# Second mixer: first attention scores moved ahead of short products, compression weights listed apart, compressed scores with the keys as weights

### What is the reference?

```python
def hybrid_mixer(x, w_in, ...):
    proj = x @ w_in                       # 256 x 1024 by 1024 x 2200
    u, q, kc, vc, ks, vs, kw, vw, g = jnp.split(proj, cuts, axis=-1)
    y_pool = pool_mixer(u, pool_w, pool_scale)            # 4 causal windows, then 4 products of 64 x 64
    k_cmp = compress(heads(kc), cmp_pos_k, cmp_k_w1, cmp_k_w2)   # 15 blocks of 32 rows: gelu(flat @ w1) @ w2
    v_cmp = compress(heads(vc), cmp_pos_v, cmp_v_w1, cmp_v_w2)
    gates = jax.nn.sigmoid(g + b_gate)
    y_nsa = nsa_mixer(...)   # per head: gated sum of softmax over 15 compressed keys, and of two
                             # causal softmaxes over 256 keys (8 heads of 96, 2 key groups)
    return jnp.concatenate([y_pool, y_nsa], axis=-1) @ w_out
```

### What was edited?

The list of weight tiles puts the compression weights of the keys ahead of the fourth chunk and those of the values behind it, and loads the sixth chunk as one tile instead of two. The compression products follow this order. The compressed scores take the keys (padded with zeros to 32 columns) as weights, one head in each strip of 32 PSUM partitions; ScalarE copies them, and TensorE turns them in the middle of the sixth chunk's second row tile. The scores of the first attention step follow the last projection, and those of the second follow them; the pool windows and the turns of the compressed weights stand behind the second step's scores, the pool products and the compressed output behind the third step's. Their code stands in functions of its own with other banks, and the emptying on ScalarE and VectorE moves to the matching steps. The core of the diff:

```diff
@@ -3589,14 +3590,18 @@
             for k in range(2):
                 src = a["w_in_2"][l][k * 512:(k + 1) * 512, c0:c0 + width].rearrange("(k p) n -> p k n", p=P)
                 self.slots.append((src, P, 4 * width))
-        for c0, width in self.CHUNKS2[0:4]:
-            columns(c0, width)
-        for w in (a["cmp_k_w1_2"][l], a["cmp_v_w1_2"][l]):
+        def compress(w):
             for j in range(2):
                 src = w[j * 16 * HD:(j + 1) * 16 * HD].rearrange("(l d) n -> d l n", d=HD)
                 self.slots.append((src, HD, 16 * HD))
-        for c0, width in self.CHUNKS2[4:6]:
+        for c0, width in self.CHUNKS2[0:3]:
             columns(c0, width)
+        compress(a["cmp_k_w1_2"][l])
+        columns(*self.CHUNKS2[3])
+        compress(a["cmp_v_w1_2"][l])
+        columns(*self.CHUNKS2[4])
+        c0, width = self.CHUNKS2[5]
+        self.slots.append((a["w_in_2"][l][:, c0:c0 + width].rearrange("(k p) n -> p k n", p=P), P, KT * width))
         for s in range(2):
             self.load_rows_of(a["w_out_2"][l], KT, 512, s * 512)
 
@@ -3631,15 +3636,30 @@
         T.engine.wait_ge(self.sem(f"slot{slot}_loaded"), T.due(f"slot{slot}_loaded", 16))
         return slot
 
-    def project2(self, T, slots, width, t, bank):
+    def project2(self, T, slots, width, t, bank, halfway=None):
 
         T.engine.wait_ge(*T.freed(bank))
+        per = KT // len(slots)
         for k in range(KT):
-            if (t, k) in ((0, 0), (1, 4)):
+            if (t, k) == (0, 0) or (t, k) == (1, per):
                 T.first = True
-            w = self.ring[:, slots[k // 4], 0:4 * width].rearrange("p (k n) -> p k n", n=width)
-            ins = self.mm(T, self.ps[:, bank, 0:width], self.hT[:, k, t * P:(t + 1) * P], w[:, k % 4, :],
+            if k == 4 and halfway:
+                halfway()
+            w = self.ring[:, slots[k // per], 0:per * width].rearrange("p (k n) -> p k n", n=width)
+            ins = self.mm(T, self.ps[:, bank, 0:width], self.hT[:, k, t * P:(t + 1) * P], w[:, k % per, :],
                           k == 0, k == KT - 1)
+        return ins
+
+    def compress2(self, T, c):
+
+        for j in range(2):
+            slot = self.tile_begins(T)
+            w = self.ring[0:HD, slot, 0:16 * HD].rearrange("p (l n) -> p l n", l=16)
+            for i in range(16):
+                n = 16 * j + i
+                o = 32 * (i % 4)
+                ins = self.mm(T, self.ps[o:o + 32, 6, c * HD:(c + 1) * HD], self.blocks[:, c, :, n], w[:, i, :],
+                              n < 4, n >= CMP_L - 4)
         return ins
 
     def project2_both(self, T, chunk, bank):
@@ -3687,21 +3707,14 @@
         self.rows_drained2(T, 2)
         self.turn_blocks2(T, 0, 4, "vector")
         self.turn_blocks2(T, 2, 5, "scalar")
+        e.wait_ge(self.sem("blocks_ready"), T.due("blocks_ready"))
+        e.wait_ge(*T.freed(6))
+        self.compress2(T, 0)
         self.project2_both(T, 3, 2)
         self.rows_drained2(T, 0)
         self.turn_blocks2(T, 4, 4, "vector")
         self.turn_blocks2(T, 6, 5, "scalar")
-        e.wait_ge(self.sem("blocks_ready"), T.due("blocks_ready"))
-        e.wait_ge(*T.freed(6))
-        for c in range(2):
-            for j in range(2):
-                slot = self.tile_begins(T)
-                w = self.ring[0:HD, slot, 0:16 * HD].rearrange("p (l n) -> p l n", l=16)
-                for i in range(16):
-                    n = 16 * j + i
-                    o = 32 * (i % 4)
-                    ins = self.mm(T, self.ps[o:o + 32, 6, c * HD:(c + 1) * HD], self.blocks[:, c, :, n], w[:, i, :],
-                                  n < 4, n >= CMP_L - 4)
+        ins = self.compress2(T, 1)
         ins.then_inc(self.sem("psum_for_vector"), 1)
         T.hand([6], "vector")
         slots = [self.tile_opens(T), self.tile_opens(T)]
@@ -3728,27 +3741,44 @@
                            self.hid_each[:, g].rearrange("p h n -> p (h n)"), self.cw2[:, 1], start=True, stop=True)
         ins.then_inc(self.sem("psum_for_vector"), 1)
         T.hand([5], "vector")
-        slots = [self.tile_opens(T), self.tile_opens(T)]
+        slots = [self.tile_opens(T)]
         ins = self.project2(T, slots, self.CHUNKS2[5][1], 0, 2)
         ins.then_inc(self.sem("psum_for_scalar"), 1)
         T.hand([2], "scalar")
         self.rows_drained2(T, 0)
-        self.turn_blocks2(T, 14, 6, "scalar")
+        e.wait_ge(*T.freed(4))
         e.wait_ge(*T.freed(5))
         e.wait_ge(*T.freed(7))
-        for t in range(TL):
-            for h in range(H):
-                g, o = h // HPG, (t * H + h) * NC
-                ins = e.matmul(self.ps[:, 7, o:o + NC], self.zT[:, h, t * P:(t + 1) * P],
-                               self.kcT[:, g * NC:(g + 1) * NC], start=True, stop=True)
-        ins.then_inc(self.sem("psum_for_vector"), 1)
-        T.hand([7], "vector")
-        ins = self.project2(T, slots, self.CHUNKS2[5][1], 1, 3)
+        for g in range(2):
+            for j in range(HPG):
+                ins = e.matmul(self.ps[32 * j:32 * j + 32, 7, g * N_LAT:(g + 1) * N_LAT], self.kcT[:, g, :],
+                               self.zT[:, g * HPG + j, :], start=True, stop=True)
+        ins.then_inc(self.sem("psum_for_scalar"), 1)
+        T.hand([7], "scalar")
+        self.turn_blocks2(T, 14, 6, "scalar")
+
+        def turn_scores():
+            e.wait_ge(*T.freed(7))
+            for t in range(TL):
+                for g in range(2):
+                    o = (2 * t + g) * P
+                    ins = e.transpose(self.ps[:, 7, o:o + P], self.cmp_columns[:, g * N_LAT + t * P:g * N_LAT + (t + 1) * P],
+                                      self.ident[:, :])
+            ins.then_inc(self.sem("psum_for_vector"), 1)
+            T.hand([7], "vector")
+
+        ins = self.project2(T, slots, self.CHUNKS2[5][1], 1, 3, turn_scores)
         ins.then_inc(self.sem("psum_for_scalar"), 1)
         T.hand([3], "scalar")
-        self.rows_drained2(T, 2)
+        self.tensor_attention2(T, l)
+
+    CMP_BANKS = (4, 5, 7, 6)
+
+    def tensor_pool_windows(self, T):
+
+        e = T.engine
         for g in range(4):
-            b = g // 2
+            b = 4 + g // 2
             if g % 2 == 0:
                 e.wait_ge(*T.freed(b))
             for s in range(TL):
@@ -3758,33 +3788,44 @@
             if g % 2:
                 ins.then_inc(self.sem("psum_for_scalar"), 1)
                 T.hand([b], "scalar")
+
+    def tensor_turn_cmp(self, T):
+
+        e = T.engine
         e.wait_ge(self.sem("cmp_weights"), T.due("cmp_weights"))
-        e.wait_ge(*T.freed(2))
+        e.wait_ge(*T.freed(7))
         for t in range(TL):
             for g in range(2):
                 o = (2 * t + g) * P
-                ins = e.transpose(self.ps[0:HPG * NC, 2, o:o + P],
+                ins = e.transpose(self.ps[0:HPG * NC, 7, o:o + P],
                                   self.cmp[:, t, g * HPG:(g + 1) * HPG, :].rearrange("p h n -> p (h n)"), self.ident[:, :])
         ins.then_inc(self.sem("psum_for_scalar"), 1)
-        T.hand([2], "scalar")
-        self.rows_drained2(T, 0)
-        e.wait_ge(*T.freed(3))
+        T.hand([7], "scalar")
+
+    def tensor_pool_products(self, T):
...
@@ -3816,19 +3857,31 @@
                                        self.v2[:, u, c, g, :], start=u == 0, stop=u == t)
             ins.then_inc(self.sem("o2_ready"), 1)
 
-        for b in range(BANKS):
-            e.wait_ge(*T.freed(b))
         for n in range(len(steps) + 2):
             if n <= last:
                 h0, t = steps[n]
                 g, keys = h0 // HPG, (t + 1) * P
-                if n >= 2:
+                if n == 0:
+                    e.wait_ge(*T.freed(4))
+                    e.wait_ge(*T.freed(6))
+                if n < 2:
+                    self.rows_drained2(T, 2 * n)
+                else:
                     e.wait_ge(self.sem("p2_ready"), done(n - 2))
                 for j in range(2):
                     out = self.ps[:, 2 * (n % 2) + j, :].rearrange("p (c n) -> p c n", c=2)[:, :, 0:keys]
                     ins = e.matmul(out, self.zT[:, h0 + j, t * P:(t + 1) * P], self.zT[:, 12 + g:16:2, 0:keys],
                                    start=True, stop=True)
                 ins.then_inc(self.sem("scores2_ready"), 1)
+            if n == 1:
+                self.tensor_pool_windows(T)
+                self.tensor_turn_cmp(T)
+            if n == 2:
+                self.tensor_pool_products(T)
+                self.tensor_cmp_out(T)
+                self.rows_drained2(T, 4)
+            if n in (3, 4):
+                T.engine.wait_ge(*T.freed(3 + n))
             if n == last + 1:
                 self.turn_y2(T, 1, 0, done(last // 2))
             if n >= 2:
@@ -3882,6 +3935,14 @@
             if s == 0 and between:
                 between()
 
+    def vector_cmp_out(self, V):
+
+        for t in range(TL):
+            for g in range(2):
```

(63 more changed lines are left out.)

### Where does the old version spend its time?

How to read it: one execution, slowest core, us unless ns; L and a number is a source line. 1 busy time by engine, 2 the same in 40 slices (tenths; PEclk the granted TensorE clock), 3 DMA queues, 4 the chain that set the end, 5 groups by cost and what they waited for, 6 DMA issues and landing times.

```text
span 2401.6 us, 31869 instructions
## 1 busy us (share of the span) xinstructions
PE 2253.7 (94%) x12570; PEld 1593.7 (66%) x12570; DVE 1402.6 (58%) x2730; ACT 490.5 (20%) x1064; POOL 203.6 (8%) x392
## 2 busy tenths in 40 slices
PE   6999889999999975999999999889999999988998
PEld 4545555864685434498688766668867876656875
DVE  2136745576676166287567752467758764247775
ACT  2122632211121145121011100411101101132110
POOL 1000002106535320000010000000000000000000
PEclk9999999999999987999999999999999999999999
DMA  8547312325443548444655546145555544504552
GB/s 290 205 155 260 124 36 76 103 88 173 127 166 121 190 140 332 151 146 156 196 191 165 154 153 191 43 140 160 157 175 179 161 160 158 162 23 159 175 153 93
DMA packets 253588, 371.31 MB, mean 155 GB/s; under 512 B 24838, under 2 KB 182144, under 8 KB 248704
## 3 DMA queue, kind: packets, MB, share of 16 engines
q1 hardware_dynamic: 235952, 332.36, 42.5%
q0 software_dynamic: 16624, 36.31, 4.7%
q10 hardware_dynamic: 864, 0.59, 0.1%
HBM read 345.10 MB, written 22.02 MB: 153 GB/s over the span
## 4 chain that ended last, share of the span: by engine, by line
PE 82%; DVE 12%; ACT 2%; DMA 2%; issue 1%; SPq 1%; DVEq 0%; ACTq 0%
PE banks L223 74%; DMA weights<-in_ada_w 1%; PE banks L3217 1%; PE banks L3829 1%; DVE big L3305 1%; SPq L2633 1%; PE banks L1767 1%; DVE big L1132 1%; PE banks L3815 1%; PE banks L2498 1%; DVE normed_rows L2068 0%; DVE statistics L1816 0%; PE banks L2980 0%; PE banks L1445 0%; DVE big L3292 0%
## 5 line engine op out<-in xcount | busy, mean ns | idle before, releaser
L223 PE MATMUL banks<-weights,big 128*128 128x256 f32 (+4 forms) x2128 | 577.8, 439 | 13.7 <-ACT big L1459 10.7
L223 PE MATMUL banks<-weights,h_columns 128*128 128x256 f32 (+4 forms) x1664 | 536.8, 478 | 14.7 <-issue 5.4
L223 PEld LDWEIGHTS banks<-weights,big 128*128 128x128 f32 (+2 forms) x2128 | 338.2, 185 | 205.5 <-issue 133.8
L223 PEld LDWEIGHTS banks<-weights,h_columns 128*128 128x128 f32 x1664 | 316.9, 192 | 206.9 <-issue 148.4
L223 PE MATMUL banks<-big 128*128 128x256 f32 x1040 | 235.4, 383 | 15.2 <-DVE big L3292 8.2
L223 PEld LDWEIGHTS banks<-big 128*128 128x128 f32 x1040 | 199.4, 192 | 44.7 <-issue 8.9
L3339 DVE TENSOR_TENSOR big<-banks,big 128x256 f32<-128x256 f32 x308 | 130.2, 423 | 91.5 <-PE banks L223 86.0
L223 PE MATMUL banks<-h_columns,weights 128*128 128x128 f32 (+1 forms) x896 | 147.1, 320 | 6.1 <-ACTq L3005 1.8
L223 PE MATMUL banks<-normed_rows,big 128*128 128x384 f32 (+2 forms) x480 | 141.0, 433 | 0.9 <-DVE big L3292 0.8
L223 PEld LDWEIGHTS banks<-h_columns,weights 128*128 128x128 f32 x896 | 129.9, 191 | 16.9 <-DVEq L3005 2.0
L2568 POOL DMA_DIRECT2D s_inside<-kernel_lags x256 | 127.4, 506 | 40.8 <-ACT statistics L2552 38.6
(11 more groups left out here) (527 smaller groups left out, 2560.8 us busy)
## 6 DMA issues: line engine op xcount, KB each, us to landing
weights<-in_mlp_w SPq DMA_DIRECT2D x52, 1024.0 KB, 5.5
weights<-in_ada_w SPq DMA_DIRECT2D x48, 1024.0 KB, 8.2
weights<-in_ffn_w_gate SPq DMA_DIRECT2D x44, 1024.0 KB, 5.3
weights<-in_ffn_w_up SPq DMA_DIRECT2D x44, 1024.0 KB, 5.4
weights<-in_ffn_w_down SPq DMA_DIRECT2D x48, 768.0 KB, 4.3
weights<-in_w_out SPq DMA_DIRECT2D x12, 1024.0 KB, 6.8
weights<-in_mlp_w SPq DMA_DIRECT2D x16, 768.0 KB, 4.5
weights<-in_w_in SPq DMA_DIRECT2D x16, 768.0 KB, 4.4
```

The source lines that it names most:

```text
L223: ins = T.engine.matmul(out, lhsT, rhs, start=start, stop=stop)
```

### What were the times without the change?

| | us |
|---|---|
| median of 3 runs | 2406.76 |
| the profiled execution's own time | 2403.36 |
| its span | 2401.6 |
| TensorE (PE) matmul busy | 2253.7 (94%) |
| VectorE (DVE) busy | 1402.6 (58%) |
| ScalarE (ACT) busy | 490.5 (20%) |
| mean DMA rate | 155 GB/s |
| mean granted TensorE clock | 0.983 of full |

### What did the forecast say?

The prediction took TensorE as the bound where the change acts. Gains of 9 to 10 us at the weights and 16 us at attention, together 25, less about 2 for new waits: 2406.8 - 23 = 2384 us, range 2374 to 2396.

### What happened to the run time?

The edit saved 1.1% of the run time.

The kernel after takes 2378.64 us (median of 3 executions, 2375.64 to 2379.32), against 2406.76 before. Of either kernel one slow execution is left out (2695.75 us after the change, 4755.17 before). The ratio is 0.9886, 95% interval 0.9872 to 0.9899: faster by 1.1%, some 27 us (28 by the medians).

What follows compares the result with a forecast made beforehand.

Steps and rivals of the forecast that it cites:

- The wait for weights: Projection behind the compression products: pauses of 2.10 and 3.27 us and slow row tiles go, 9 to 10 us gained.
- The start of attention: First attention mask starts at about 1509, not 1519.78; 8 us a layer kept at the fourth, 16 in two layers.
- The part of the 11 us: At the fourth mask: VectorE's four copies of the compressed output stand ahead of it, so only 8 of 11 us stay.
- New waits between the interleaved products: Waits on banks between the interleaved products give back about 2 us of the gain.
- The way to the other side: Products between scores wait for banks, TensorE's clock falls, attention takes 8 us longer per layer: 2414 us; slower 0.03.

### Why was the prediction right?

The main cause of the 27 us is that TensorE passes the two mixers without pauses and at full clock up to the fourth attention mask: both mixers together shrank from 220.57 to 192.90 us. Of these 27.7 us the stretch with the compression products gave 9.7, the stretch from the compressed scores to the fourth mask 19.5, and the rest of attention took 1.6 back.

- The wait for weights: forecast 9 to 10 us in both layers, from pauses of 2.10 and 3.27 us and a slow row tile behind each, since the transfers would start some 10 us earlier. In layer one they started 13.7 us behind the turn that opens the mixer, where it had been 21.1; that is 7.4 us earlier and was enough, since both waits went. The stretches gave 9.7 us, and with the new weight order alone the kernel took 8.7 us less. The term was right in mechanism and size. Its size does not hold in every kernel, though: with the old weight order put back into the whole change the kernel took only 4 us more (the two intervals overlap). The second layer's wait was 3.27 and 3.33 us in the two kernels with old weight order and old scores, and 2.05 and 2.03 us in the two with old weight order and new scores, though the transfers began 21.1 us behind the opening turn in all four; why is open.
- The start of attention: forecast 16 us, of 11 us at the first mask. At the first mask the 11 us came (11.25 us behind the compressed softmax before, none after). The two stretches to the fourth mask and the rest of attention together gave 19.5 - 1.6 = 17.9. The size was nearly right, in part by luck, because its reason holds only in part. The prediction laid it to the short products' order. At full clock the order shortens the stretch by 4 us a layer, from 25.5 or 25.6 to 21.5. The form of the compressed scores gives 2.0 us a layer more, 23.5 to 21.5. Those are 12 us in two layers; the remaining 7.5 of the 19.5 us are low clock, which was at 0.89 and 0.84 in this stretch and is 1.00 now. The prediction counted low clock only behind the wait for weights.
- The part of the 11 us that the prediction did not keep at the fourth mask it laid to VectorE's four copies of the compressed output ahead of that mask. The copies stand there, but they were done at 1519.58 and the mask, at 1521.77, waited 2.19 us for its scores: what sets it is TensorE, which was busy without a pause from the compressed scores on.
- The low clock of this stretch had two places. The profiles are of eight kernels, which have none, some or all of the three parts of the change, with two layers each. At the compressed scores, or in the projection right behind them, the clock fell in 5 of the 8 layers with the old form and in none of the 8 with the new one, while TensorE was busy without a gap. At the third attention scores, behind a pause of some 2 us that only the old order of the short products has, it was low in all 4 layers with old order and old form, in 1 of the 4 with old order and new form, and in none of the 8 with the new order. In the kernel before, the second place cost more: some 6.7 us in two layers (third scores 3.78 us where 1.98 is full clock, the turns behind them 1.91 for 1.04, the fourth scores 2.67 and 2.42 for 1.88), against 1.6 us at the projection behind the compressed scores of layer two. Its rows, timeline of the kernel before:

```profile
1523.45 3.78 PE L3829 MATMUL banks<-big 96*128 96x512 f32 x4 [2.06 <-ACT normed_rows L3942]
...
2093.61 5.33 PE L223 MATMUL banks<-weights,h_columns 128*128 128x256 f32 x16
...
2114.45 3.78 PE L3829 MATMUL banks<-big 96*128 96x512 f32 x4 [2.06 <-ACT normed_rows L3942]
```

- So the form and the order each take low clock away, and the form, which the prediction counted at 2 us of work and did not sum apart, takes the more: alone, with the pauses of the old order in place, it brought the stretch to full clock in both layers and took 13.7 us off the kernel. The order alone took 11.8 us, and in its profile the low clock at the old scores or right behind them was there in both layers; the weight order alone took 8.7. The three intervals overlap in part. The three sum to 34, more than the 27 of the whole, since form and order each win back some of the same low clock and the weight order is worth only 4 us on top of the other two. These are single profiles of each kernel. What it is in the old scores, products of 15 columns, that goes with the low clock was not tried apart, and why the same pause lowers the clock in some layers and not in others is open.
- New waits between the interleaved products: 2 us were put down for them and as good as none came: TensorE was busy 21.47 of 21.47 us there. What was given back, 1.6 us in layer one, came later, at a mean clock of 0.95 near the end of attention.
- The way to the other side, pauses between interleaved products that lower the clock, did not come: with new form and new order the clock was 1.00 from the compressed scores to the fourth mask in all four layers seen.

The Trainium skill (TensorEngine Tiling (Array Packing), When to Use Tiling) advises, where the moving operand has 64 columns or fewer, to swap the operands and use column tiles, four of them at 32 columns. The traces agree and give its price here: 1.07 us in place of 3.64 for the compressed scores, to which 0.60 for four turns and a copy of 0.58 us on ScalarE must be added.

### What carries over to other kernels?

When a stage is read from a trace, write its length as work at full clock, pauses, and low clock, each from rows: here the three were about 4, 11.5 and 12 us of the gain, and parts that look separate shared the third. A ring of weight slots is ordered by when a slot comes free: put small, quickly used tiles between large ones, so that no two large transfers start just ahead of their use. Short products that only feed the end of a stage belong under the waits of the chain that sets its length, behind the products that start this chain.

### What was not expected of the hardware?

- Sixteen products of 128 x 15 with new weights each (3.64 us, the weight path busy for 3.65 us beside them) fell to half clock, or the projection right behind them did, in 5 of 8 layers, with TensorE busy without a gap; at the same scores as products of 32 weight columns and 256 moving ones in four strips (1.07 us) this came in none of 8.
- A pause is not enough by itself: 2.06 to 2.07 us ahead of the third scores left the clock at full (1.98 us for four records) in three of four layers with the new scores, and the same pause had them at 3.78 us in the fourth and at low clock in all four layers with the old scores.
- Sixteen records of 256 columns in four strips took 1.07 us, 67 ns each, where a record of 256 columns over the full array takes some 230 (16 in 3.72 us).
